# A hybrid attention, Fourier and expert step on one core: conditioning fused with the input projection, the row of negated maxima carried by transfers

## The diff under test

The modulation stage is gone as a stage. Its loads, products and copies run at the head of the input projection: the blocks of w_mod land in space that F, ckvT and kpeT fill later, and are issued in turn with the pieces of w_in. The splits of the first five pieces stand between the copies of the blocks. The loads of the context attention, and the first two of the latent attention, are issued at the end of the Fourier stage. In the preamble of the latent attention the copies and splits of the keys' rotary rows move from VectorE to ScalarE and GpSimd, and the value units stand between the first chunks. In every group the four products with the identity and ScalarE's copy are replaced by four transfers between SBUF partitions, one for each column of maxima; the score product waits for them. The core of the diff:

```diff
         }
...
-            context_attention(nc, a, pers)
+            pers["a_w_ukv"] = sbm("w_ukv_head", [P, NOPE + VH])
+            pers["a_q_group"] = sbm("q_group", [QK, 4, P])
+            with ExitStack() as early:
+                pers["c_w_ukv"] = early.enter_context(nc.sbuf_tensor("c_w_ukv", [P, H, NOPE + VH], F32))
+                pers["c_qT"] = early.enter_context(nc.sbuf_tensor("c_qT", [QK + 1, H, CTX], F32))
+                pers["c_loaded"] = early.enter_context(nc.semaphore("c_loaded"))
+                pers["a_w_loaded"] = mid.enter_context(nc.semaphore("a_w_loaded"))
+                pers["a_q_loaded"] = mid.enter_context(nc.semaphore("a_q_loaded"))
+                pers["sems"] += [pers["c_loaded"], pers["a_w_loaded"], pers["a_q_loaded"]]
+                fourier(nc, a, pers)
+                context_attention(nc, a, pers)
             attention(nc, a, pers)
             clear_semaphores(nc, pers["sems"])
             mixing_out(nc, a, pers)
...
     sems.clear()
...
         cT_done, cT_read, final_st = sem("in_cacheT"), sem("in_cacheT_read"), sem("in_states_out")
         mods, gs1, F, ckvT, kpeT, ident = (t[k] for k in ("mods", "gs1", "F", "ckvT", "kpeT", "ident"))
+        vcol, scol = t["vec_cols"], t["silu_cols"]
+
+        wm = [F[:, 4 * n:4 * n + 4, :].rearrange("p a (b c) -> p (a b) c", c=BC) for n in range(4)]
+        wm += [v[:, 0:DK * BC].rearrange("p (k c) -> p k c", c=BC) for v in (ckvT, kpeT)]
+        wm += wm[0:2]
+        mw_loaded = [sem(f"mod_w_loaded{n}") for n in range(NB)]
+        vec_loaded, vecT_done, vecT_copied = sem("mod_vec_loaded"), sem("mod_vecT"), sem("mod_vecT_copied")
...
+            sp.dma_start(ident[:], a["k_ident"]).then_inc(vec_loaded, 16)
...
+            def load_block(n):
+                if n >= 6:
+                    sp.wait_ge(block_done, n - 5)
+                sp.dma_start(wm[n], w_m[:, :, n * BC:(n + 1) * BC]).then_inc(mw_loaded[n], 16)
+
+            for n in range(3):
+                load_block(n)
+                if n == 1:
+                    load_x(0)
             for i, (k, w, hi, _) in enumerate(pieces):
+                if i + 3 < NB:
+                    load_block(i + 3)
                 if i >= WR:
                     sp.wait_ge(whi_done, i - WR + 1)
                     sp.wait_ge(wlo_done, i - WR + 1)
...
+            act.wait_ge(vecT_copied, 1)
+            nc.scalar.activation(scol[:], vcol[:, 0:2 * DK].rearrange("p (c k) -> p c k", c=2), ACT.Silu)\
+                .then_inc(silu_done, 1)
             act.wait_ge(zeroed, 2)
...
-            act.dma_start(cs[:], a["k_rope_cos"].rearrange("(n p) r -> p n r", p=P)).then_inc(rows_loaded, 16)
-            act.dma_start(sn[:], a["k_rope_sin"].rearrange("(n p) r -> p n r", p=P)).then_inc(rows_loaded, 16)
...
                 act.wait_ge(xT_done, 2 * n + 1)
                 last_done(act, hlo_done, n, 2)
                 last_done(act, pf_done, n)
+                if is_int(n) and n == 0:
+                    act.wait_ge(chain, 2)
                 for k in range(HK):
                     nc.scalar.activation(hT[:, k, :], xT_ps[0][:, k * P:(k + 1) * P], ACT.Identity,
                                          scale=gs1[:, k, kind:kind + 1], bias=mods[:, k, kind:kind + 1]).then_inc(hTa, 1)
...
                     nc.scalar.copy(h_hi[:, b * HK:(b + 1) * HK, :], hT[:, b * HK:(b + 1) * HK, :]).then_inc(hhi_done, 1)
 
             squares(0)
-            act.wait_ge(cT_done, 1)
-            nc.scalar.copy(ckvT[:, 0:PAST], sT_ps[:]).then_inc(cT_read, 1)
             for i, (k, w, hi, _) in enumerate(pieces):
-                if i == EARLY:
+                if i == 7:
                     modulate(0)
+                    act.wait_ge(cT_done, 1)
+                    nc.scalar.copy(ckvT[:, 0:PAST], sT_ps[:]).then_inc(cT_read, 1)
                 act.wait_ge(w_loaded[i % WR], 16 * (i // WR + 1))
                 nc.scalar.copy(hi[:, k, :], raw[i % WR][:, 0:w]).then_inc(whi_done, 1)
+                if i == 4:
+                    for rows, table in ((cs, "k_rope_cos"), (sn, "k_rope_sin")):
+                        act.dma_start(rows[:], a[table].rearrange("(n p) r -> p n r", p=P)).then_inc(rows_loaded, 16)
...
-            nc.vector.tensor_copy(kpeT[NOPE:QK, 0:PAST], qT_ps[NOPE:QK, :]).then_inc(cT_read, 1)
-            for i, (k, w, hi, lo) in enumerate(pieces):
-                if i == EARLY:
-                    modulate(0)
+            def w_rest(i):
+                k, w, hi, lo = pieces[i]
                 dve.wait_ge(whi_done, i + 1)
                 split_lo(nc.vector, lo[:, k, :], raw[i % WR][:, 0:w], hi[:, k, :]).then_inc(wlo_done, 1)
+
+            nc.vector.memset(t["neg_half"][:], -0.5).then_inc(half_set, 1)
+            dve.wait_ge(vecT_done, 1)
+            nc.vector.tensor_copy(vcol[:], v_ps[:, 0:VEC_ROWS]).then_inc(vecT_copied, 1)
+            for n in range(NB):
+                if 4 <= n:
+                    w_rest(n - 4)
+                    if n == NB - 1:
+                        w_rest(4)
+                dve.wait_ge(block_done, n + 1)
+                nc.vector.tensor_copy(mrow[:, n * BC:(n + 1) * BC], mp[n % NPS][0:2, 0:BC]).then_inc(block_read, 1)
+                if n == 2:
+                    scale(0)
+            dve.wait_ge(vecT_copied, 1)
+            dve.wait_ge(modT_done, 1)
+            bias = vcol[:, VEC_BIAS:VEC_BIAS + SEGS * DK].unsqueeze(2).to_broadcast([P, SEGS * DK, 2])
+            nc.vector.tensor_tensor(mods[:, 0:SEGS * DK, :],
+                                    v_ps[:, 0:2 * SEGS * DK].rearrange("p (q k) -> p q k", k=2), bias, ALU.add)\
+                .then_inc(biased, 1)
+            dve.wait_ge(biased, 1)
+            scaled_gain(nc.vector, Chain(dve, chain, 2, 0).link, gs1, mods, vcol, 1, 2)
+            modulate(0)
+            for i in range(5, len(pieces)):
+                w_rest(i)
+                if i == 6:
+                    dve.wait_ge(cT_done, 2)
+                    nc.vector.tensor_copy(kpeT[NOPE:QK, 0:PAST], qT_ps[NOPE:QK, :]).then_inc(cT_read, 1)
...
+            def mods_transposed(n):
+                pe.wait_ge(block_read, n + 1)
+                for q in range(n * BC // P, (n + 1) * BC // P):
+                    last = nc.tensor.transpose(v_ps[:, 2 * q:2 * q + 2], mrow[:, q * P:(q + 1) * P], ident[0:2, 0:2])
+                return last
+
+            pe.wait_ge(vec_loaded, 96)
+            nc.tensor.transpose(v_ps[:, 0:VEC_ROWS], vrow[:], ident[0:VEC_ROWS, 0:VEC_ROWS]).then_inc(vecT_done, 1)
+            pe.wait_ge(silu_done, 1)
+            for n in range(NB):
+                pe.wait_ge(mw_loaded[n], 16)
+                for k in range(DK):
+                    last = nc.tensor.matmul(mp[n % NPS][0:2, 0:BC], scol[:, :, k], wm[n][:, k, :],
+                                            start=(k == 0), stop=(k == DK - 1))
+                last.then_inc(block_done, 1)
+                if n >= 1:
+                    mods_transposed(n - 1)
+            transpose_x(0)
+            mods_transposed(NB - 1).then_inc(modT_done, 1)
+
             pe.wait_ge(cache_loaded, 32)
             for n in range(KC):
                 last = nc.tensor.transpose(sT_ps[:, n * P:(n + 1) * P], ckv_c[:, n, :], ident[:])
...
             for n in range(KC):
                 last = nc.tensor.transpose(qT_ps[:, n * P:(n + 1) * P], kpe_c[:, n, :], ident[:])
             last.then_inc(cT_done, 1)
-            pe.wait_ge(cT_read, 2)
-
             def step(n):
                 if active(n, 1, NT):
                     m = n - 1
...
+                    if is_int(m) and m == 0:
+                        pe.wait_ge(cT_read, 2)
...
+            sp.dma_start(t["c_w_ukv"][:], a["w_ukv"][0].rearrange("c (h d) -> c h d", h=H)).then_inc(t["c_loaded"], 16)
+            for i in range(CT):
+                sp.dma_start(t["c_qT"][0:QK, :, i * P:(i + 1) * P], a["s_q"][i]).then_inc(t["c_loaded"], 16)
+            sp.dma_start(t["a_w_ukv"][:], a["w_ukv"][0][:, 0:NOPE + VH]).then_inc(t["a_w_loaded"], 16)
+            sp.dma_start(t["a_q_group"][:], a["s_q"][CT:CT + 4, :, 0, :].rearrange("n p q -> p n q"))\
+                .then_inc(t["a_q_loaded"], 16)
...
-            for i in range(CT):
-                src = a["s_q"][i].rearrange("p h q -> p h q")
-                sp.dma_start(qc[0:QK, :, i * P:(i + 1) * P], src).then_inc(loaded, 16)
...
                 dve.wait_ge(max_done, done(j, s, S))
-                dve.wait_ge(row_done, group_done(j, g - 1))
+                if behind(j, g - 1):
+                    dve.wait_ge(row_loaded, 64 * (j * G + g))
                 nc.vector.tensor_reduce(nm[:], mx[:], AX.X, ALU.max, negate=True).then_inc(nm_done, 1)
 
-        def pe_row(pe, j, g, units):
-
-            pe.wait_ge(nm_done, j * G + g + 1)
-            pe.wait_ge(row_copied, group_done(j, g - 1))
-            pe.wait_ge(unit_split, 1 + units)
-            for i in range(TG):
-                last = nc.tensor.matmul(kv_ps[0:1, i * P:(i + 1) * P], nm[:, i:i + 1], ident_r[:],
```

(165 more changed lines are left out.)

## The program it belongs to

```python
mods = split(silu(c) @ w_mod + b_mod, 6)            # shift1, scale1, gate1, shift2, scale2, gate2
h = rmsnorm(x, norm1_g) * (1 + scale1) + shift1
q_lat, kv_lat, k_pe, f_in = split(h @ w_in)          # 256, 128, 32, 512 columns
q = (rmsnorm(q_lat, q_norm_g) @ w_uq)                # 8 heads of 64 + 32
ckv = rmsnorm(kv_lat, kv_norm_g)
k_nope, v = split(ckv @ w_ukv)                       # per head 64 and 64
attn = softmax((q_nope k_nope^T + q_pe k_pe^T) * 96 ** -0.5) @ v    # latent: 2560 keys, context: 256 keys
fmix = real(fft2(f_in)) @ w_fmix
x = x + gate1 * (concat(attn, fmix) @ w_out)
# then modulated norm, expert-choice experts (16), gated residual, final norm
```

## Baseline

| | |
|---|---|
| median of 3 runs | 2791.17 us (2791.15 to 2793.0) |
| profiled execution, own time | 2788.48 us |
| its span in the profile | 2786.7 us |
| mean granted TensorE clock | 0.934 |
| TensorE busy, whole span | 2514.6 us (90%) |
| TensorE busy, 500 to 800 us (latent attention) | 299.77 of 300 us, clock 0.98 |
| VectorE, ScalarE, GpSimd busy there | 253.59, 235.01, 232.68 us |
| TensorE busy, 0 to 40 us | 30.85 us |
| TensorE busy, 40 to 100 us | 38.87 us, clock 0.80 |
| TensorE busy, 447 to 500 us | 38.27 us, clock 0.71 |
| GpSimd, one 128x512 split (L129) | 1288 ns mean, 640 of them |

### Profiler output for the unedited kernel

One profiled execution on the slowest core, in us unless ns is written; L12 is line 12 of the kernel. 1 busy time (PEld: TensorE's weight loads), 2 busy tenths in 40 slices (PEclk: granted clock), 3 DMA queues, 4 the chain that ended last, 5 costly groups with the idle time before them and its releaser, 6 DMA issues. The chain is left out here.

```text
span 2786.7 us, 45759 instructions
## 1 busy us (share of the span) xinstructions
PE 2514.6 (90%) x13598; PEld 2084.3 (75%) x13599; DVE 1880.2 (67%) x3334; ACT 1489.5 (53%) x2694; POOL 1237.3 (44%) x1149
## 2 busy tenths in 40 slices
PE   5999777999999999999999799983499999999990
PEld 3899764687878787878787678862388989989880
DVE  2444474788888888888888644338767667676653
ACT  2444232578877787878787622221055555455433
POOL 0333200578777777878788623322011222212214
PEclk8999898899999999999999999985599999999995
DMA  6222200000000000000000133332178778787747
GB/s 214 66 72 71 68 13 25 19 23 22 24 23 23 22 23 23 23 22 23 22 22 26 55 109 111 113 111 51 32 206 209 208 180 225 182 205 209 180 105 288
DMA packets 248596, 254.03 MB, mean 91 GB/s; under 512 B 20800, under 2 KB 212272, under 8 KB 248176
## 3 DMA queue, kind: packets, MB, share of 16 engines
q1 hardware_dynamic: 227872, 202.35, 24.1%
q0 software_dynamic: 10752, 38.05, 6.5%
q10 hardware_dynamic: 9808, 11.68, 1.2%
HBM read 196.15 MB, written 56.07 MB: 91 GB/s over the span
## 5 line engine op out<-in xcount | busy, mean ns | idle before, releaser
L129 POOL TENSOR_TENSOR probT_lo<-probT,probT_hi 128x512 fp32r<-128x512 f32 x640 | 818.7, 1288 | 249.9 <-ACT probT_hi L1455 211.6
L1259 DVE TENSOR_REDUCE chunk_max<-A_ps 128x1 f32<-128x512 f32 x640 | 437.0, 684 | 147.3 <-PE A_ps L1251 134.6
L1452 ACT ACTIVATE probT<-S_ps 128x512 f32<-128x512 f32 x640 | 382.1, 597 | 194.1 <-PE S_ps L1361 160.5
L1514 DVE TENSOR_TENSOR sum_ps<-sum_ps,probT 128x512 f32<-128x512 f32 x608 | 417.8, 687 | 10.5 <-ACT probT L1452 9.9
L1455 ACT CAST probT_hi<-probT 128x512 fp32r<-128x512 f32 x640 | 397.4, 621 | 20.3
L2194 POOL DMA_INDIRECT s_acc<-ys,idx x48 | 79.9, 1664 | 463.5 <-DVE ys L2327 395.3
L1251 PE MATMUL A_ps<-k_hi,q_hi 96*128 96x512 f32 x640 | 263.4, 415 | 12.6 <-DVE k_lo L129 7.6
L1399 PE MATMUL O_ps<-probT_hi,v_hi_lo 128*128 128x512 f32 x640 | 265.4, 415 | 0.0
L1359 PE MATMUL S_ps<-q_hi,k_hi 97*128 97x512 f32 x640 | 259.9, 406 | 3.4 <-issue 2.3
L1401 PE MATMUL O_ps<-probT_lo,v_hi_lo 128*128 128x512 f32 x640 | 254.9, 398 | 1.5 <-POOL probT_lo L129 1.5
L1360 PE MATMUL S_ps<-q_lo,k_hi 96*128 96x512 f32 x640 | 255.2, 399 | 0.0
(11 more groups left out here) (393 smaller groups left out, 5893.2 us busy)
## 6 DMA issues: line engine op xcount, KB each, us to landing
w_piece<-in_w_e_gate SPq DMA_DIRECT2D x64, 512.0 KB, 6.5
w_piece<-in_w_e_up SPq DMA_DIRECT2D x64, 512.0 KB, 7.3
w_piece<-in_w_e_down SPq DMA_DIRECT2D x64, 512.0 KB, 7.2
kpeT<-in_w_mod SPq DMA_DIRECT2D x32, 512.0 KB, 3.8
s_rows<-row SPq DMA_DIRECT2D x18, 520.0 KB, 3.0
s_acc<-kpeT SPq DMA_DIRECT2D x18, 512.0 KB, 2.6
z<-s_acc SPq DMA_DIRECT2D x18, 512.0 KB, 7.3
wm<-in_w_mod SPq DMA_DIRECT2D x8, 1024.0 KB, 11.8
```

The source lines that it names most:

```text
L129: return eng.tensor_tensor(lo, src, hi.bitcast(F32), ALU.subtract)
L1259: nc.vector.reduce_max(mx[:, i, c:c + 1], A_ps[s % 2][:], AX.X).then_inc(max_done, 1)
L1452: nc.scalar.activation(prob[s % RING][:], S_ps[s % 2][:], ACT.Exp, scale=SCALE).then_inc(exp_done, 1)
L1514: ins = nc.vector.tensor_tensor(sum_ps[:], sum_ps[:], prob[s % RING][:], ALU.add)
```

## On the chip

New time over old: 0.9839, so faster.

The changed kernel takes 2748.35 us (median of 4 runs, 2745.18 to 2749.63) against 2792.09 us for the kernel before beside it: a ratio of 0.9839, 95% interval 0.9822 to 0.9856. It is faster by 43.7 us. In a later round it took 2747.22 us against 2790.16 us, 0.9849 (0.9830 to 0.9867). The profiled execution took 2749.63 us, the slowest of its four, and its span is 2747.8 us; the span of before was 2786.7 us, of an execution that was faster than its median. So the two traces show 38.9 of the 43.7 us.

A forecast was written before the change was run, and what follows sets the result against it. Each stretch had its own limit: loads and waits before the projection and attentions, TensorE (busy 299.77 of 300 us) in the steady part. Terms 14 + 8 + 3 + 7.5 = 32.5 us, from 2791.2 to about 2758 us, range 2743 to 2774.

The forecast's parts named there:

- 14 us from the fusion: Start of the kernel: first projection product near 48 us instead of 61.70, 14 us off, between 10 and 18.
- 8 us from the early load of the context attention's queries (c_qT): Before the context attention: TensorE's 10.7 us wait for c_qT shrinks to a stage border, 8 us off.
- 3 us from the new preamble of the latent attention: Before the long attention: 7.6 us wait traded for GpSimd's rests, about 6.4 us each, holding ScalarE's exponentials; 3 us off.
- 7.5 us from the row, 0.24 us in 31 groups: Steady attention groups: without four row products, value product starts are 0.22 us apart instead of 0.46; 7.5 us off.
- The way to the other side: the transfers land too late: Row transfers land 2 us late in each of 32 groups, giving 64 us back, about 2822 us; chance of slower 0.04.

## Afterwards

### Why the prediction was right in its sum and wrong in one mechanism

The forecast was 2758 us with a range of 2743 to 2774; measured were 2748.35 us, 43.7 us off instead of 32.5. The main cause of the faster kernel is that TensorE does projection work from 48.24 us instead of 61.70: the loads and splits of the weights and the norm of the first tile run under the conditioning's products, and the tile's transposes stand right behind them. From the last conditioning product to the first projection product it took 5.8 us instead of 24.0. With the conditioning put back as a stage of its own the kernel was 18 to 21 us slower, the largest of the terms. Second and third, of like size, are the early loads (13 to 16 us slower without them by the times, 8.4 and 11.5 by the spans of the traces) and the row transfers (10.6 us off when made alone in the kernel before).

- *14 us from the fusion.* The first product was forecast near 48 us and came at 48.24. The term left out the 3.8 us inside the first tile, which took 15.9 us instead of 19.8; the forecast had allowed for a gain there by a higher clock, without a number. But the clock was the smaller part: the tile ran at 1.2 GHz for 3.2 us instead of 4.4, worth about 0.6 us by half the difference. TensorE's idle time within the tile fell from 3.4 to 0.6 us, as waits of 1.0 us for a piece of weights and of 1.8 us for the normed latents are gone. Measured 17.3 us in the traces.
- *8 us from the early load of the context attention's queries (c_qT).* The two traces of the changed kernel show 8.6 and 7.2. A stage border of 3.3 us is what is left of a wait of 10.7. Right.
- *3 us from the new preamble of the latent attention.* The two traces show 1.4 and 4.6, near the number, but the step that failed is its reason: that GpSimd's rests, with ScalarE waiting for them, hold the start. The rests end at 466.58 us, and the first exponential starts at 474.59. What held it was SyncE's order: the first row's transfers stood behind a wait for those rests and behind a 512 KB load. With these transfers moved ahead of both, and the rests left as they are, the kernel took 2737.6 us instead of 2747.2. The new preamble brings the maxima 8.4 us earlier in one trace and 12.2 in the other, counted from the first keys, and 8.1 and 8.7 of that were given back between the maxima and the first scores. Of these 0.6 us are the transfers themselves, slower than the products, and the rest is the order. That the number came out near is luck: a larger gain and a loss of another cause than the forecast's nearly cancel.
- *7.5 us from the row, 0.24 us in 31 groups.* The mechanism was right and the term too small: the row also slowed the value product behind it by 0.05 us, and ScalarE's late copy held the next group's first score product, another 0.18. A like group is 0.5 us shorter, which makes 15.5 us. In all the groups gained 10.9 us in one trace and 15.6 in another, 12.1 in the kernel before with this alone. The difference goes in the main with two things. One is the clock: over these groups TensorE ran at 1.2 GHz for 23.2 us in before, for 29.0 and 18.2 in the two traces of the changed kernel and for 26.3 with the row transfers alone, and near half of such time is lost, as score products start 0.43 us apart there and 0.23 at 2.4 GHz. The other is a return of the loop, at which TensorE stood 2.3 us in before and with the transfers alone, 4.6 and 2.9 in the changed kernel. An estimate with both gives 10.3, 17.4 and 13.9 us where 10.9, 15.6 and 12.1 were measured. Why the clock and the return differ stays open.
- *The way to the other side: the transfers land too late.* It was close. The forecast gave them 3.5 us and the room 4 to 5. From the reduction of the maxima to the first score product it took 4.2 us where nothing stood ahead (458.52 to 462.76), and the room in the groups is 4.5 to 5 us, 4.0 in the last. In 24 of the 31 later groups the last of the four transfers landed 0.6 to 1.1 us ahead of the product. The waits for later groups' rows came to under 1 us in all.

### What to carry to other kernels

When a hand-over moves from a compute engine to a queue, read the issuing engine's program from top to bottom: a transfer inherits every wait written ahead of it, and here one such wait and the load behind it ate 7.5 of the 8.4 us that the new preamble was worth in one trace, and 8.0 of 12.2 in another. Price an instruction that is taken away at every place where it is waited for, not only where it runs: the row's products cost 0.24 us a group where they ran and as much again around them and at the group's border. When a stage is fused into the next, go on past the next stage's first product: here 3.8 of the 17.3 us lay inside its first tile, mostly waits for weights and for a norm whose input was read late.

### What the runs showed of the hardware

- Four transfers of 128 single 4-byte elements each, from 128 partitions to one, cost SyncE 2.4 us of issuing in most groups (up to 3.2), and each landed 2.0 us after its issue in the median (1.9 to 3.7). The Trainium skill ("DMA: Bandwidth & Descriptors", section "Anatomy of one DMA — SWDGE (gpsimd) path") gives a fixed cost of about 2.0 us for a transfer issued by GpSimd; the trace agrees with it for these, issued by SyncE.
- Behind a 512 KB load on the same queue the four took 5.8 us from first issue to first use, and 4.0 us with nothing ahead.
- Four products of one column with 128 moving columns took 0.24 us at the full clock, 0.06 us each. The Trainium skill ("TensorE: Matmul & The Clock Gate", section "Wait — 56ns, not 53.3ns?") gives 55.6 ns from start to start for 128 columns at the full clock; the trace agrees to within 0.01 us.
- Two splits of 32x2560 took GpSimd 11.3 us, 5.6 us each, where a 128x512 split takes 1.29 us; five of those would be 6.4 us, as the forecast had it.
- The same preamble, from the first keys to the first maxima, took 28.0 us at a mean granted clock of 0.63 and 24.3 us at 0.85.
